# One decoder layer with routed experts on one core: the second token tile's way through the router, and the first gather

### What does this kernel compute?

```python
mod = silu(c) @ w_ada[l] + b_ada[l]
shift_m, scale_m, gate_m, shift_f, scale_f, gate_f = split(mod, 6)
h = rmsnorm(x, g_pre_mix) * (1 + scale_m) + shift_m
y = hybrid_mixer(h, ...)                       # ends in merged @ w_o
x = x + gate_m * rmsnorm(y, g_post_mix)
h = rmsnorm(x, g_pre_ffn) * (1 + scale_f) + shift_f
logits = h @ w_router + b_router               # (256, 32)
top_val, top_idx = top_k(logits, 4); top_w = softmax(top_val)
# for each expert e, for its tokens:
gu = h[tok] @ w_gu[e] + b_gu[e]                # 1024 -> 2048
gate, up = minimum(gu[:, :1024], 7), clip(gu[:, 1024:], -7, 7)
y = ((up + 1) * gate * sigmoid(1.702 * gate)) @ w_down[e] + b_down[e]
x = x + gate_f * rmsnorm(sum over experts of top_w * y, g_post_ffn)
```

### Which lines change?

For the second token tile the router no longer reads the shifted tile. It turns the residual `xs`, multiplies it with router weights that GpSimd has multiplied by the modulation (`wrs`), scales the logits by the norm's factor and adds the shift's own logits, computed beforehand. The shift and scale of the second tile are applied later, half of it after its selection. The first gather reads the f32 tile with an f32 0/1 matrix (`sgat32`); the bf16 parts of the second tile are made by ScalarE and GpSimd, behind the table. The output banks are zeroed ahead of the second selection's counts. The experts 0 to 2 are written out ahead of TensorE's loop over groups of three, with no table read for the first one's start. The first loads of four ring slots wait for other events. Some semaphores are merged; those parts of the diff are left out.

```diff
@@ -206,6 +206,8 @@
         wpart = zT[:, 128:128 + 3 * NT * NE // 2].bitcast(BF16)
         IW = P + 4
         THIRDS, THIRD_BANK = ((0, 2), (2, 5), (5, 8)), (2, 0, 1)
+        sgat32 = zT[:, 256:256 + NT * SLOTS]
+        wrs = qkv[:, 1536:1536 + KD * NE]
         wcol, wsix = ssum[:, 0:1], mx[:, 0:6]
         at = CONST["cos"][0]
         bgu = cst[:, at:at + 2 * F // P * NE]
...
@@ -396,11 +398,10 @@
             sp.wait_ge(s["h2"], 4)
             for g in (OWN + 2, OWN + 3):
                 load(g // UPE, g)
-            sp.wait_ge(s["lg_ps"], NT)
+            sp.wait_ge(s["lg_ps"], 3)
             load(OWN // UPE, OWN)
-            sp.wait_ge(s["pch"], 2)
-            sp.wait_ge(s["h2t_ps"], 4)
-            sp.wait_ge(s["hb0"], 2)
+            sp.wait_ge(s["gat"], 1)
+            sp.wait_ge(s["pch"], 6)
             load((OWN + 5) // UPE, OWN + 5)
             sp.wait_ge(s["tab_v"], 1)
             group(0, RING, GROUP)
...
@@ -443,15 +444,24 @@
                                    bias_in[b, :, :, f, :]).then_inc(s["bgu_in"], 16)
 
             pool.memset(mbx[:, 2 * D + 512:3 * D], 0.0).then_inc(s["pch"], 1)
-            first = slice(0, D)
-            pool.wait_ge(s["hb0"], 1)
-            pool.tensor_tensor(gv[1][:, first], gv[0][:, first], hb[:, 0, 0, :], ALU.subtract).then_inc(s["pch"], 1)
-            pool.wait_ge(s["pch"], 2)
-            pool.tensor_copy(hb[:, 1, 0, :], gv[1][:, first]).then_inc(s["pch"], 1)
-            pool.wait_ge(s["pch"], 3)
-            pool.tensor_tensor(hb[:, 2, 0, :], gv[1][:, first], hb[:, 1, 0, :], ALU.subtract).then_inc(s["pch"], 1)
-            pool.wait_ge(s["pch"], 4)
-            pool.wait_ge(s["hb1"], 2)
+            def parts(t, done):
+
+                a = slice(t * D, (t + 1) * D)
+                pool.wait_ge(s["hb0"], t + 1)
+                pool.tensor_tensor(gv[1][:, a], gv[0][:, a], hb[:, 0, t, :], ALU.subtract).then_inc(s["pch"], 1)
+                pool.wait_ge(s["pch"], done + 1)
+                pool.tensor_copy(hb[:, 1, t, :], gv[1][:, a]).then_inc(s["pch"], 1)
+                pool.wait_ge(s["pch"], done + 2)
+                pool.tensor_tensor(hb[:, 2, t, :], gv[1][:, a], hb[:, 1, t, :], ALU.subtract).then_inc(s["pch"], 1)
+                pool.wait_ge(s["pch"], done + 3)
+
+            parts(0, 1)
+            pool.wait_ge(s["mix_q"], 8)
+            pool.wait_ge(s["g2_a"], 1)
+            pool.tensor_tensor(wrs.rearrange("p (k n) -> p k n", k=KD), wrt[:, :].rearrange("p (k n) -> p k n", k=KD),
+                               gcol.rearrange("p (k n) -> p k n", n=1).broadcast_to([P, KD, NE]), ALU.mult).then_inc(s["wrs_v"], 1)
+            pool.wait_ge(s["tab_v"], 1)
+            parts(1, 4)
             pool.memset(ffn[:, 1536:1920], 0.0).then_inc(s["y_rdy"], 1)
...
@@ -632,38 +642,49 @@
                 act.activation(qkv[:, QUARTER_AT[t][n]:QUARTER_AT[t][n] + BLK], mixed(t, n), ACT.Square, accum_out=ssum[:, 4 * t + n:4 * t + n + 1]).then_inc(s["mix_q"], 1)
 
             def first_root(t):
-                act.wait_ge(s["eps_in"], 1)
+                act.wait_ge(s["zeros"], 3)
                 act.wait_ge(s["xss"], 2 * t + 1)
                 act.activation(rsc[:, t:t + 1], ssum[:, 8 + t:9 + t], ACT.Sqrt, bias=eps128[:, 0:1], scale=1.0 / D).then_inc(s["xss"], 1)
 
+            def half_square(t, q):
+                a = slice(t * D + q * 512, t * D + (q + 1) * 512)
+                act.wait_ge(s["x1"], 2 * t + q + 1)
+                act.activation(qkv[:, HALF_AT[t][q]:HALF_AT[t][q] + 512], xs[:, a], ACT.Square, accum_out=ssum[:, 10 + 2 * t + q:11 + 2 * t + q]).then_inc(s["hss"], 1)
+
             def second_root(t):
-                for q in range(2):
-                    a = slice(t * D + q * 512, t * D + (q + 1) * 512)
-                    act.wait_ge(s["x1"], 2 * t + q + 1)
-                    act.activation(qkv[:, HALF_AT[t][q]:HALF_AT[t][q] + 512], xs[:, a], ACT.Square, accum_out=ssum[:, 10 + 2 * t + q:11 + 2 * t + q]).then_inc(s["hss"], 1)
                 act.wait_ge(s["hss"], 4 * t + 3)
                 act.activation(rsc[:, 4 + t:5 + t], mstat[:, t:t + 1], ACT.Sqrt, bias=eps128[:, 0:1], scale=1.0 / D).then_inc(s["hss"], 1)
 
-            def columns_copy(t):
-                for q in range(2):
-                    act.wait_ge(s["h2t_ps"], 2 * t + q + 1)
+            def columns_copy(n, t, b=4, halves=(0, 1)):
+                for q in halves:
+                    act.wait_ge(s["h2t_ps"], 2 * n + q + 1)
                     act.activation(hTk[:, 4 * q:4 * q + 4, t * P:(t + 1) * P],
-                                   B[4 + q][:, :].rearrange("p (k x) -> p k x", k=4), ACT.Copy).then_inc(s["h2t"], 1)
+                                   B[b + q][:, :].rearrange("p (k x) -> p k x", k=4), ACT.Copy).then_inc(s["h2t"], 1)
 
             for n in range(4):
                 quarter_square(0, n)
             first_root(0)
+            half_square(0, 0)
+            half_square(0, 1)
             second_root(0)
             quarter_square(1, 0)
             act.wait_ge(s["h2"], 2)
             act.activation(hb[:, 0, 0, :], gv[0][:, 0:D], ACT.Copy).then_inc(s["hb0"], 1)
             quarter_square(1, 1)
-            columns_copy(0)
+            columns_copy(0, 0)
             quarter_square(1, 2)
             quarter_square(1, 3)
             first_root(1)
+            act.wait_ge(s["lg_ps"], 1)
+            columns_copy(1, 0, 6)
+            act.wait_ge(s["g2t_ps"], 1)
+            act.activation(gcol, B[3][:, 0:8], ACT.Copy).then_inc(s["g2_a"], 1)
+            half_square(1, 0)
+            columns_copy(2, 1, halves=(0,))
+            half_square(1, 1)
             second_root(1)
-            columns_copy(1)
+            act.wait_ge(s["h2"], 4)
+            act.activation(hb[:, 0, 1, :], gv[0][:, D:2 * D], ACT.Copy).then_inc(s["hb0"], 1)
             for t in range(NT):
                 act.wait_ge(s["lg_v"], t + 1)
                 act.activation(rt[:, 64 + t * NE:64 + (t + 1) * NE], rt[:, t * NE:(t + 1) * NE], ACT.Exp,
...
@@ -1062,20 +1083,24 @@
                     v.scalar_tensor_tensor(out=xs[:, a], in0=gv[0][:, a], scalar=rsc[:, 2 + t:3 + t], in1=xs[:, a],
                                            op0=ALU.mult, op1=ALU.add).then_inc(s["x1"], 1)
 
-            def second_norm(t):
+            def second_norm(t, turned=False):
                 for q in range(2):
                     a = slice(t * D + q * 512, t * D + (q + 1) * 512)
                     dve.wait_ge(s["x1"], 2 * t + q + 1)
+                    if turned and q == 1:
+                        dve.wait_ge(s["h2t_ps"], 6)
+                        v.tensor_copy(hTk[:, 4:8, t * P:(t + 1) * P], B[5][:, :].rearrange("p (k x) -> p k x", k=4)).then_inc(s["x1t_v"], 1)
                     chain(v.tensor_tensor(gv[1][:, a], xs[:, a], G2[:, q * 512:(q + 1) * 512], ALU.mult))
                 dve.wait_ge(s["hss"], 4 * t + 2)
                 v.tensor_tensor(mstat[:, t:t + 1], ssum[:, 10 + 2 * t:11 + 2 * t], ssum[:, 11 + 2 * t:12 + 2 * t], ALU.add).then_inc(s["hss"], 1)
                 dve.wait_ge(s["hss"], 4 * t + 4)
                 chain(v.reciprocal(rsc[:, 6 + t:7 + t], rsc[:, 4 + t:5 + t]))
                 settle()
-                for q in range(2):
-                    a = slice(t * D + q * 512, t * D + (q + 1) * 512)
-                    v.scalar_tensor_tensor(out=gv[0][:, a], in0=gv[1][:, a], scalar=rsc[:, 6 + t:7 + t], in1=SH2[:, q * 512:(q + 1) * 512],
-                                           op0=ALU.mult, op1=ALU.add).then_inc(s["h2"], 1)
+
+            def shifted(t, q):
+                a = slice(t * D + q * 512, t * D + (q + 1) * 512)
+                v.scalar_tensor_tensor(out=gv[0][:, a], in0=gv[1][:, a], scalar=rsc[:, 6 + t:7 + t], in1=SH2[:, q * 512:(q + 1) * 512],
+                                       op0=ALU.mult, op1=ALU.add).then_inc(s["h2"], 1)
 
             lgt, ex, selt, eqt, tmp, cum, wts, posm = (rt[:, i * 64:(i + 1) * 64] for i in range(8))
             misc = rt[:, 512:640]
@@ -1087,8 +1112,15 @@
                 e = slice(t * NE, (t + 1) * NE)
                 m8 = mx[:, 8 * t:8 * t + 8]
                 fourth = m8[:, TOPK - 1:TOPK]
-                dve.wait_ge(s["lg_ps"], t + 1)
-                chain(v.tensor_tensor(lgt[:, e], B[0][:, e], rbr, ALU.add))
+                if t == 0:
+                    dve.wait_ge(s["lg_ps"], 1)
+                    chain(v.tensor_tensor(lgt[:, e], B[0][:, e], rbr, ALU.add))
+                else:
+                    dve.wait_ge(s["lg_ps"], 2)
+                    chain(v.tensor_tensor(rbr, B[3][:, 2 * NE:3 * NE], rbr, ALU.add))
+                    settle()
+                    dve.wait_ge(s["lg_ps"], 3)
+                    chain(v.scalar_tensor_tensor(out=lgt[:, e], in0=B[0][:, e], scalar=rsc[:, 7:8], in1=rbr, op0=ALU.mult, op1=ALU.add))
                 settle()
                 chain(v.max(m8, lgt[:, e]))
                 settle()
@@ -1112,36 +1144,24 @@
                 dve.wait_ge(s["pos_ps"], t + 1)
```

(133 more changed lines are left out.)

### What did one profiled run look like?

How to read it: one execution, slowest core, us unless ns; L and a number is a source line. 1 busy time by engine, 2 the same in 40 slices (tenths; PEclk the granted TensorE clock), 3 DMA queues, 4 the chain that set the end, 5 groups by cost and what they waited for, 6 DMA issues and landing times.

```text
span 1296.2 us, 22653 instructions
## 1 busy us (share of the span) xinstructions
PE 1260.8 (97%) x8126; PEld 643.5 (50%) x8127; DVE 531.7 (41%) x1518; ACT 257.5 (20%) x545; POOL 18.8 (1%) x32
## 2 busy tenths in 40 slices
PE   8999999999899999999999999999999999999886
PEld 6899888889433343343334334333433433433222
DVE  1366996244633343343334334333332433333224
ACT  2252003402211121122112112211111211111112
POOL 0010000003000000000000000000000000000000
PEclk8999999999999999999999999999999999999999
DMA  9956678098899999999999999299999999999995
GB/s 319 346 199 190 200 231 289 33 349 299 323 421 422 421 422 421 423 422 421 423 422 422 422 421 422 120 397 422 422 422 409 424 421 422 422 422 422 421 421 217
DMA packets 111375, 468.78 MB, mean 362 GB/s; under 512 B 8896, under 2 KB 57168, under 8 KB 62064
## 3 DMA queue, kind: packets, MB, share of 16 engines
q1 hardware_dynamic: 108992, 461.43, 89.0%
q0 software_dynamic: 1776, 6.73, 1.4%
q10 hardware_dynamic: 576, 0.18, 0.1%
HBM read 467.27 MB, written 1.05 MB: 361 GB/s over the span
## 4 chain that ended last, share of the span: by engine, by line
PE 79%; SPq 12%; DMA 5%; DVE 1%; issue 1%; ACT 1%; DVEq 0%; ACTq 0%
PE bank L1746 30%; PE bank L1777 16%; SPq L351 12%; PE bank L1304 10%; DMA ring<-in_w_gu 4%; PE bank L1703 4%; PE bank L1726 3%; PE bank L1346 2%; PE bank L1764 2%; PE bank L1645 2%; PE bank L1615 2%; DMA ring<-in_w_ada 1%; PE bank L1512 1%; PE bank L1524 1%; PE bank L1522 1%
## 5 line engine op out<-in xcount | busy, mean ns | idle before, releaser
L1746 PE MATMUL bank<-ring,oT 128*64 128x512 f32 x1584 | 351.5, 596 | 11.0 <-DMA ring<-in_w_gu 8.5
L1746 PEld LDWEIGHTS bank<-ring,oT 128*64 128x64 f32 x1584 | 112.6, 137 | 243.4 <-issue 218.3
L1777 PE MATMUL bank<-ring,oT 128*64 128x512 f32 x864 | 191.4, 595 | 0.0
L1242 DVE COPY gates<-bank 128x512 f32<-128x512 f32 x37 | 42.1, 1137 | 307.7 <-PE bank L1746 307.7
L684 ACT ACTIVATE gates<-bank 128x512 f32<-128x512 f32 x37 | 42.9, 1159 | 482.9 <-PE bank L1746 482.9
L1304 PE MATMUL bank<-hT,ring 128*128 128x256 f32 x512 | 114.9, 381 | 0.1
L1777 PEld LDWEIGHTS bank<-ring,oT 128*64 128x64 f32 x864 | 59.5, 136 | 109.4 <-issue 92.2
L1304 PEld LDWEIGHTS bank<-hT,ring 128*128 128x128 f32 x512 | 95.9, 190 | 15.4 <-issue 3.3
L1264 DVE TENSOR_TENSOR gates<-gates,mbx 128x512 f32<-128x512 f32 x37 | 25.6, 693 | 185.7 <-ACT gates L697 185.7
L691 ACT ACTIVATE oT<-zT 128x192 f32<-128x192 f32 (+1 forms) x111 | 38.3, 345 | 124.6 <-DVE zT L1255 124.6
L1703 PE MATMUL bank<-cst,qkv 128*128 128x64 bf16 x1776 | 57.7, 193 | 2.4
(11 more groups left out here) (345 smaller groups left out, 1266.8 us busy)
## 6 DMA issues: line engine op xcount, KB each, us to landing
ring<-in_w_gu SPq DMA_DIRECT2D x170, 1024.0 KB, 20.9
ring<-in_w_down SPq DMA_DIRECT2D x88, 1024.0 KB, 23.2
mod<-in_w_gu SPq DMA_DIRECT2D x22, 1024.0 KB, 23.9
ring<-in_w_ada SPq DMA_DIRECT2D x21, 1024.0 KB, 7.8
rows<-in_w_gu SPq DMA_DIRECT2D x21, 1024.0 KB, 24.6
hT<-in_w_gu SPq DMA_DIRECT2D x21, 1024.0 KB, 23.9
mod<-in_w_down SPq DMA_DIRECT2D x20, 1024.0 KB, 20.5
ring<-in_w_in SPq DMA_DIRECT2D x18, 1024.0 KB, 9.9
```

Source lines behind the costliest of these rows:

```text
L1242: v.tensor_copy(chunks(1), B[1][:, :].rearrange("p (v x f) -> p v x f", v=2, f=2)).then_inc(s["gu_v"], 1)
L1746: ins = pe.matmul(B[n][64 * half:64 * half + 64, :], xg[:, u * SLOTS:(u + 1) * SLOTS], w[:, half * F + n * 512:half * F + (n + 1) * 512], ...
L1777: ins = pe.matmul(B[2][64 * half:64 * half + 64, :], actT[:, f * SLOTS:(f + 1) * SLOTS], w[:, (f % 2) * D + half * 512:(f % 2) * D + (half ...
```

### How long did it take before?

| | before |
|---|---|
| time, median of 3 runs | 1298.86 us |
| profiled execution, its own time | 1298.05 us |
| its span | 1296.2 us |
| TensorE busy, share of the span | 1260.8 us, 97% |
| VectorE busy | 531.7 us, 41% |
| ScalarE busy | 257.5 us, 20% |
| GpSimd busy | 18.8 us, 1% |
| HBM read, mean rate over the span | 467.27 MB, 361 GB/s |
| mean granted TensorE clock | 0.994 |

### What did the forecast say?

Short VectorE, ScalarE and TensorE steps bound the kernel ahead of the expert loop, the weight stream behind it. Experts start about 1.3 us earlier, 0.8 us kept: 1298.86 - 0.8 = about 1298.1 us, range 1294.6 to 1301.4 us.

### What happened to the run time?

The edit cost 0.62% of the run time.

| | before | after |
|---|---|---|
| time, median | 1298.1 us (5 runs, 1297.33 to 1301.27) | 1307.22 us (5 runs, 1306.42 to 1309.48) |
| profiled execution, its own time | 1298.05 us | 1306.45 us |
| its span | 1296.2 us | 1304.4 us |
| mean granted TensorE clock over the span | 0.994 | 0.987 |

The ratio to the kernel before is 1.0062, 95% interval 1.0051 to 1.0074, so about 8 us. The two medians of the table lie 9.1 us apart; 21 other executions of the kernel before, beside the experiments, had a median of 1299.17 us (1296.39 to 1301.55), which gives the 8 us. I had forecast 1298.1 us.

The account below looks back on a forecast made before the run.

Parts of the forecast that it names:

- The second selection about 2 us and the expert table almost 3 us earlier: Second tile's router: steps removed from the chain bring the selection about 2 us, the table almost 3 us earlier.
- The first gather in f32 takes about 3.9 us: First gather: 32 f32 passes, about 3.9 us, against 1.56 us for 48 bf16 passes, giving back 2.3 us.
- The written-out experts may save 0.8 us: Between gather and first expert matmul, 2.51 us: the written-out group with one table read fewer may save 0.8 us.
- The saturated stream begins at about 341 us as before; 1.3 us are mostly lost: Weight stream at the expert loop's start: late loads fill idle time; of TensorE's 1.3 us, 0.8 us is kept.
- The slower way that I named: GpSimd passes or cold expert code hold the late load and stream by 5 us: 1303.9 us; slower by over 0.3%: 0.12.

### Why was the prediction wrong?

**The cause of the slowdown.** The change took away most of the filler matmuls that had held TensorE's clock through the router of the second tile (matmuls whose result nobody reads; 29 became 7), and put the whole chain of that stretch on TensorE. The granted clock fell to 0.50, which is 1.2 of the two levels 1.2 and 2.4 GHz, from 326 to 336.5 us and from 340 to 347 us. Before, it was full up to 338 us. Ten fillers put back into the changed kernel took it from 1307.22 to 1303.25 us (1.0062 to 1.0028 of the kernel before), although they lengthen the chain by 2.2 us. Taking the 23 fillers ahead of the second tile's turning out of the kernel before, and nothing else, cost it 0.26%: 1301.92 against 1299.17 us.

**"The second selection about 2 us and the expert table almost 3 us earlier."** This step failed. The prediction added up what left the chain and held TensorE's passes at their durations before (0.12 us for a logits pass); it had no term for the clock or for the fillers that went. Measured from the small matmul that makes the first tile's positions (319.81 us before, 321.13 us after, since this execution lay 1.3 us later up to there), the selection was ready 2.5 us later (13.6 against 11.1 us behind it) and the table was written 3.1 us later (338.61 against 334.24 us). The 16 logits passes of the second tile took 3.46 us where the same passes at full clock took 1.87 us, the zeroing 2.09 for 1.14 us, the kept fillers 2.05 for 1.14 and 1.63 for 0.91 us. TensorE's own order added to it: the turning of the shift and 16 one-column passes that turn the scale (3.0 us) stood ahead of the residual's turning and held it back by about 1 us, and the zeroing, now ahead of the second selection's positions, ended 1.3 us after the selection was ready.

**"The first gather in f32 takes about 3.9 us."** Right at full clock: 3.75 and 3.76 us in two runs. In the changed kernel it took 4.98 us, since the clock fell again inside it. I counted the 2.3 us of the longer gather as lost. With that gather alone in the kernel before, they delayed the experts by only 0.7 us, and the time was 1300.1 us (1.0004, no difference clear of the noise). For before, the first expert matmul waited for the reading of the table, written at 334.4 us and 2.5 us old when it began, and not for the gather.

**"The written-out experts may save 0.8 us."** The gap between gather and first expert matmul did shrink, from 2.51 to 0.87 us, but because the gather now ends last. With the experts back in the loop it was 0.97 us and the time 1307.28 us, against 1307.22 us of the changed kernel. The step took a wait for the table as the price of the loop.

**"The saturated stream begins at about 341 us as before; 1.3 us are mostly lost."** That the weight stream binds was right, and it is why the delay stayed to the end: 2.5 MB fewer had been moved by 353 us, 5.9 us at 422 GB/s, and TensorE waited for weights again by about 680 us and from 1100 us on. But the first reload of a freed ring slot came at 347.06 in place of 339.48 us, 6.3 us later by distance, and the stream stood idle from 326 to 336 us. The first loads of four ring slots, which now wait for the shifted tile and the gather, I had put about 4 us later and the last of them near 335 us, as filling idle time; they came 8.2 us later by distance, and the last at 342.65 us. With three of the four issued 5.5 and 3.1 us sooner, by the shift put back ahead of the second selection, the kernel took 1307.99 us, and with the ten fillers as well 1303.64 us: no gain either time. That doesn't show them harmless, since in both profiles the gather ran slow from end to end or nearly (7.06 and 6.65 us) and still held back the fourth load.

**The slower way that I named** (late GpSimd passes or cold code of the written-out experts, 1303.9 us) was not the one. With ten fillers the GpSimd passes were still as late against the table, and the stream had no gap there (426 GB/s from 338 to 342 us). The clock was not among my reasons at all, though the kernel before shows 46 filler passes in this very stretch (5.38 us from 319.95 us on).

The Trainium skill, page "TensorE: Matmul & The Clock Gate", Part 1 under "What's actually happening", says that the clock gate has two states, which a monitor sets by how busy the engine has been. The traces agree on the two levels (0.50 and 1.00). That TensorE shows as busy in a profile was not enough here: it had work in 2.00 of 2.00 us in each window from 324 to 330 us, and the clock fell at about 326 us.

**What stays open.** With ten fillers the changed kernel is still 0.28% (3.6 us) above the kernel before. Not all of that is the clock: four of its executions with a mean granted clock of 0.996 took 1302.08 to 1303.74 us, five of the kernel before at 0.996 took 1296.67 to 1299.16 us. In its profile the table was written 0.6 us later than before by distance, with the fillers' 2.2 us in it, so by estimate the new router would be about 1.6 us earlier at full clock without them, not 3. The experts began 1.6 us later, the other 1.0 us of it behind the f32 gather, for whose copy they waited, and the first reload came 2.7 us later: the clock fell at 340 us here too, right behind their start, and the reload came 3.7 us after it (2.6 us in the kernel before). No run held the clock without fillers on the chain, so how the rest divides between fillers, gather and late loads isn't shown. Whether the new router would win then was not tried.

### What carries over to other kernels?

Price a TensorE chain at both clock levels before passes are taken out of it or shortened, and treat filler matmuls on an idle engine as part of the chain's price: here 23 of them were worth 2.7 us, and the engine had been idle there otherwise. A VectorE chain with TensorE waiting beside it can be shorter than a TensorE chain that is never idle, since the first leaves room for the fillers: here the table was written 14.4 us behind the first tile's position matmul before, and 17.5 us after. When an engine's first wait after a stage has two releasers close together, read when each was ready: removing the later one alone buys only the difference, and lengthening the earlier one costs only what goes beyond it (2.2 us more of gather, experts 0.7 us later).

### What did the runs show of the hardware?

- The clock fell while TensorE was busy without a gap. What it did from 321.3 to 326 us were 16 transposes, 16 passes of one row and one column (1.94 us) and passes for the shift's logits. With ten fillers among them it stayed at 1.00 up to about 340 us, and in an execution of the kernel with fillers and early shift up to about 336 us. In the kernel before without its 23 fillers it fell to 0.50 by 326 us as well, there at the end of 5.2 us in which TensorE was idle.
- A pass with a 128x128 f32 stationary operand costs about 0.12 us with 32, 64 or 128 columns at full clock (1.87/16, 3.75/32, 5.38/46). So does a pass that multiplies a stationary operand of one row by a single column (1.94/16). At half clock the 32-column pass takes 0.216 us (3.46/16).
- The same code holds the clock longer in one execution than in another: the kernel with ten fillers and the early shift took 1303.15 us at a mean granted clock of 0.994 and 1307.46 us at 0.988.
